# A two-layer transformer on one core: the gMLP's spatial weights get a buffer of their own and are loaded and transposed during the first FFN, the first slice's blocks stand two units apart, and the identity is loaded first

## The edit

The spatial weights get a buffer of their own (`g_wsT`, allocated below the FFN's memory) that takes the load as well as the transposed result, in place. The load is planned behind the third slice of the first FFN and waits for no engine any more, except that GpSimd issues it after the bias store and the first load of `post_g`; the four transposes follow in the plan with low priority. The waits for the FFN's last matmul, the rotary table and the bias store move from the load to the first gelu that writes `g_v`, and `mix` waits for the last transposed group. The first slice of the first FFN goes from lag 5 to lag 2. ScalarE's queue issues the identity before the gain rows.

```diff
+        spatial = ExitStack()
+        wsT = sb("g_wsT", [P, 16, P], F32, spatial)
         setup = ExitStack()
...
             g_v = sb("g_v", [P, NB, 2 * D], F32, scope)
-            wsT = sb("g_wsT", [P, 16, P], F32, scope)
...
-        ws_nat = g_v[:, 0, :].rearrange("p (g c) -> p g c", g=16)
+        spatial.close()
...
-                g = Group(("silu", f, s), nT, n_arrival(f"f{f}"), items, None if s == 0 and f else 5)
+                g = Group(("silu", f, s), nT, n_arrival(f"f{f}"), items, 5 if s else None if f else 2)
...
                 if s == 0 and post is not None:
                     plan.emit(("post_load", f"f{f}"))
+                if s == 2 and f == 0:
+                    plan.emit(("ws_load",))
+                    plan.chain(2, plan.seen("ws_load"), *[("ws_turn", q) for q in range(4)], low=True)
...
-        plan.emit(("ws_load",))
-        plan.chain(2, plan.seen("ws_load"), *[("ws_turn", q) for q in range(4)])
-
         def gv_items(s0):
             def items(b):
-                first = [plan.seen("ws_turn", 3), ("gelu", "V", s0, b)]
+                first = [("gelu", "V", s0, b)]
...
             def ws_turn(q):
                 e.wait_ge(ws_in.sem, ws_in.after("ws"))
-                transpose(("ws", q), [ws_nat[:, 4 * q + k, :] for k in range(4)])
+                transpose(("ws", q), [wsT[:, 4 * q + k, :] for k in range(4)])
 
             def mix(b, s0):
+                if b == 0 and s0 == 0:
+                    e.wait_ge(tbank.sem(("ws", 3)), tbank.emptied(("ws", 3)))
...
         def act_program(e):
+            e.dma_start(cst[:, 0:P], d["c_packed"][:, 0:P]).then_inc(ident_in.sem, ident_in.mark("ident"))
             e.dma_start(rows[0:n_first, :], flat(d[gains[0][0]]).rearrange("(r p) -> r p", p=P)).then_inc(gain0_in.sem, gain0_in.mark("gain0"))
-            e.dma_start(cst[:, 0:P], d["c_packed"][:, 0:P]).then_inc(ident_in.sem, ident_in.mark("ident"))
...
                     if b == 0:
-                        e.wait_ge(turned_out.sem, turned_out.after(("ws", 3)))
+                        e.wait_ge(unit_used.sem, unit_used.after((groups["down", 0].units[-1], 1)))
+                        e.wait_ge(act_out.sem, act_out.after("rope"))
+                        e.wait_ge(bias_out.sem, bias_out.all())
...
             def ws_load():
-                e.wait_ge(unit_used.sem, unit_used.after((groups["down", 0].units[-1], 1)))
-                e.wait_ge(act_out.sem, act_out.after("rope"))
-                e.wait_ge(bias_out.sem, bias_out.all())
-                e.dma_start(ws_nat, d["gmlp_w_s"][0].rearrange("g t c -> t g c")).then_inc(ws_in.sem, ws_in.mark("ws"))
+                e.dma_start(wsT[:, :, :], d["gmlp_w_s"][0].rearrange("g t c -> t g c")).then_inc(ws_in.sem, ws_in.mark("ws"))
```

## What the kernel has to compute

```python
def swiglu(n, w_gate, w_up, w_down):
    return (jax.nn.silu(n @ w_gate) * (n @ w_up)) @ w_down

def gmlp_mixer(n, w_in, ln_g, ln_b, w_s, b_s, w_out):
    b, s, _ = n.shape
    z = jax.nn.gelu(n @ w_in)
    u, v = jnp.split(z, 2, axis=-1)
    v = layer_norm(v, ln_g, ln_b)
    v = v.reshape(b, s // CHUNK, CHUNK, GMLP_GROUPS, GMLP_GROUP_DIM)
    causal = jnp.tril(jnp.ones((CHUNK, CHUNK), dtype=w_s.dtype))
    w = w_s * causal
    sv = jnp.einsum('gtc,bncgd->bntgd', w, v) + jnp.transpose(b_s)[None, None, :, :, None]
    return (u * sv.reshape(b, s, GMLP_HALF)) @ w_out

def first_block(...):
    ...
    for layer in range(DEPTH):
        f = swiglu(rms_norm(h, ffn_pre_g[layer, 0]), ffn_w_gate[layer, 0], ffn_w_up[layer, 0], ffn_w_down[layer, 0])
        h = h + 0.5 * rms_norm(f, ffn_post_g[layer, 0])
        n = rms_norm(h, mix_pre_g[layer])
        if layer < N_A_LAYERS:
            m = gmlp_mixer(n, gmlp_w_in[layer], ...)
        ...
```

## Where the time went without the edit

| what | value |
|---|---|
| time, median of 3 runs | 1651.86 us (1651.04 to 1653.71) |
| the profiled execution's own time | 1652.49 us |
| its span in the profile | 1650.7 us |
| TensorE (PE) busy | 1596.9 us, 97% of the span |
| VectorE (DVE) busy | 965.9 us, 59% |
| ScalarE (ACT) busy | 777.0 us, 47% |
| GpSimd (POOL) busy | 76.9 us, 5% |
| DMA | 285.16 MB, mean 173 GB/s |

### One profiled run, no edit

How to read it: one execution, slowest core, us unless ns; L and a number is a source line. 1 busy time by engine, 2 the same in 40 slices (tenths; PEclk the granted TensorE clock), 3 DMA queues, 4 the chain that set the end, 5 groups by cost and what they waited for, 6 DMA issues and landing times.

```text
span 1650.7 us, 19832 instructions
## 1 busy us (share of the span) xinstructions
PE 1596.9 (97%) x7758; PEld 1314.5 (80%) x7758; DVE 965.9 (59%) x1247; ACT 777.0 (47%) x1021; POOL 76.9 (5%) x127
## 2 busy tenths in 40 slices
PE   7999979999999899999989999999999889999998
PEld 5888868888888788887868888888887667888887
DVE  6554567656563765536666563755447876665543
ACT  5444444455452544536545452644446435454431
POOL 2000011000000100001000000000002210000000
PEclk9999989999999899999999999999999989999999
DMA  7654546556564555544346564565455332655541
GB/s 253 210 187 169 185 156 215 203 168 206 177 204 147 166 174 183 198 160 147 121 140 206 185 197 158 175 201 191 166 184 147 116 114 83 226 178 190 179 169 74
DMA packets 129996, 285.16 MB, mean 173 GB/s; under 512 B 15522, under 2 KB 30112, under 8 KB 129904
## 3 DMA queue, kind: packets, MB, share of 16 engines
q1 hardware_dynamic: 126784, 275.37, 49.7%
q0 software_dynamic: 2640, 7.59, 1.7%
q10 hardware_dynamic: 480, 0.93, 0.2%
HBM read 282.78 MB, written 1.06 MB: 172 GB/s over the span
## 4 chain that ended last, share of the span: by engine, by line
PE 82%; issue 11%; DVE 4%; ACT 1%; DMA 1%; POOL 1%; SPq 0%; DVEq 0%; POOLq 0%; ACTq 0%
PE ps L956 25%; PE ps L958 25%; PE ps L957 25%; PE ps L946 4%; DVE w_lo L1467 1%; PE ps L1173 1%; DMA g_v<-in_gmlp_w_s 1%; PE ps L1026 0%; PE ps L1143 0%; PE ps L1139 0%; DMA w_raw<-in_ffn_w_up 0%; PE ps L1126 0%; POOL stat L2012 0%; DVE stat L1742 0%; PE ps L1136 0%
## 5 line engine op out<-in xcount | busy, mean ns | idle before, releaser
L1467 DVE TENSOR_TENSOR w_lo<-w_raw,w_hi 128x1024 fp32r<-128x1024 f32 (+2 forms) x525 | 630.4, 1217 | 428.3 <-ACT w_hi L1240 423.4
L1240 ACT ACTIVATE w_hi<-w_raw 128x1024 fp32r<-128x1024 f32 (+2 forms) x525 | 546.6, 1053 | 480.5 <-PE ps L958 454.0
L956 PE MATMUL ps<-w_hi,nT_hi 128*128 128x512 f32 (+2 forms) x1504 | 581.8, 387 | 19.3 <-DVE w_lo L1467 11.4
L958 PE MATMUL ps<-w_hi,nT_lo 128*128 128x512 f32 (+2 forms) x1504 | 569.1, 378 | 0.0
L957 PE MATMUL ps<-w_lo,nT_hi 128*128 128x512 f32 (+2 forms) x1504 | 568.1, 378 | 0.0
L956 PEld LDWEIGHTS ps<-w_hi,nT_hi 128*128 128x128 f32 x1504 | 287.1, 191 | 74.6 <-DVE w_lo L1467 15.9
L958 PEld LDWEIGHTS ps<-w_hi,nT_lo 128*128 128x128 f32 x1504 | 286.9, 191 | 53.0
L957 PEld LDWEIGHTS ps<-w_lo,nT_hi 128*128 128x128 f32 x1504 | 287.4, 191 | 47.7
L956 PE MATMUL ps<-w_hi,f_hT_hi 128*128 128x512 f32 x528 | 209.3, 396 | 0.0
L958 PE MATMUL ps<-w_hi,f_hT_lo 128*128 128x512 f32 x528 | 208.4, 395 | 0.0
L957 PE MATMUL ps<-w_lo,f_hT_hi 128*128 128x512 f32 x528 | 208.2, 394 | 0.0
(11 more groups left out here) (289 smaller groups left out, 1028.0 us busy)
## 6 DMA issues: line engine op xcount, KB each, us to landing
w_raw<-in_ffn_w_gate SPq DMA_DIRECT2D x264, 256.0 KB, 3.0
w_raw<-in_ffn_w_up SPq DMA_DIRECT2D x264, 256.0 KB, 3.5
w_raw<-in_ffn_w_down SPq DMA_DIRECT2D x132, 512.0 KB, 3.9
w_raw<-in_w_in SPq DMA_DIRECT2D x36, 512.0 KB, 3.6
w_raw<-in_gmlp_w_in SPq DMA_DIRECT2D x32, 512.0 KB, 4.9
w_raw<-in_gmlp_w_out SPq DMA_DIRECT2D x16, 512.0 KB, 4.5
w_raw<-in_mla_w_o SPq DMA_DIRECT2D x8, 512.0 KB, 4.1
w_raw<-in_w_out SPq DMA_DIRECT2D x8, 512.0 KB, 4.6
```

What stands on the lines that cost most here:

```text
L956: e.matmul(dst, x[0], w[0], start=start, stop=False, skip_group_check=True)
L958: return e.matmul(dst, x[1], w[0], start=False, stop=stop, skip_group_check=True)
L1240: e.activation(w_hi[:, j % SPLIT, 0:a * w], w_raw[:, j % RAW, 0:a * w], ACT.Copy).then_inc(hi_made.sem, hi_made.mark(j))
L1467: e.tensor_tensor(w_lo[:, j % SPLIT, 0:a * w], w_raw[:, j % RAW, 0:a * w], hi.bitcast(F32), ALU.subtract).then_inc(lo_made.sem, lo_made.ma ...
```

## Timing with the edit

Faster: a run takes 1.0% less time than it did.

| | before | after |
|---|---|---|
| time, median | 1651.99 us | 1635.49 us |
| ratio, 95% interval | | 0.9898 (0.9881 to 0.9915) |
| span in the profile | 1650.7 us | 1633.7 us |
| TensorE busy | 1596.9 us | 1592.1 us |

The account below looks back on a forecast made before the run. The prediction took TensorE, busy 97% of the span, as the bound. Its gain was 12.2 (stall) + 2.5 (start) - 1.5 (VectorE) = 13.2 us, giving 1638.6 us, between 1634.0 and 1644.0; faster 0.95.

Parts of the forecast that it names:

- The stall's price: Behind the first FFN: TensorE's 9.3 us wait for the spatial load plus 2.9 us lost to slow clock, 12.2 us saved.
- the transposes only move: Spatial weights' transposes, moved from behind the first FFN: their own TensorE work only changes place, with no separate gain or cost.
- The start: First FFN's first slice: lag 2 fills TensorE's holes, at most 4.5 us; 2.5 counted after next slice and spatial load.
- The deduction for VectorE: Without the stall, VectorE must do residual, second block's norm and weight splits while TensorE runs: 1.5 us taken off.
- The rival, a starved weight stream: Spatial load starves weights for 10.3 us, clock falls 2.9, block 1's preparations delay splits: 1655.7 us; slower had chance 0.02.
- The identity's place: Identity issued before the gain rows on ScalarE's queue: worth a few tenths of a us at most.

## Looking back

### Why the prediction was right, and which of its terms were not

**The main cause of the gain is that TensorE no longer stands, in its fixed order, behind a transfer that has just been issued.** Before, the transposes of the spatial weights came next after the first FFN, and the load they needed could only leave when the FFN's last matmul freed the memory: TensorE stood still for 9.3 us and then ran 5.2 us at a granted clock of 0.50, that is at 1.2 GHz (window of the trace before, columns as in the windows above):

```profile
218.20:223.40 5.20, 5.20 (x15) 4.23 (x16) 3.37 (x6) 0.00 (x0) 0.94 (x3) 0.50 0.00 0
```

With the load early and the transposes left at their old place, the kernel took 1635.15 us; with the load as late as before and the transposes one group of units later, 1635.85 us (the kernel before, measured beside these two, took 1653.05); the whole change took 1635.49 us, before 1651.99. Either cure suffices, so it was neither the lateness of the load nor the place of the transposes alone, but the two next to each other. In both, the buffer of its own and the rest of the change are kept; whether the old shared buffer could have served was not tried. The Trainium skill ("PSUM — Partial Sum Buffer", section "Engine vs sequencer instructions") states that matmuls start in program order; the trace agrees, since the matmuls behind the first transposes, whose operands had all been written by 211.8 us, started only at 218.96 us, after them.

**The stall's price was about right.** The prediction put 12.2 us on it, 9.3 of waiting and 2.9 of slow clock. With the transposes at the same place and only the load moved, the stretch from the FFN's end to the first matmul with the spatial weights fell from 71.7 to 59.8 us, by 11.8 (of unrounded times); less the 9.3 that leaves 2.5 us for the slow clock, close to the 2.6 that 5.2 us at half the clock lose. Part of the closeness is luck: with lag 2 (block 1 two units behind block 0) as the only change the same stall remained, and measured against that trace its price is 10.5 us. The prediction said that the transposes only move, and no run shows otherwise: they cost TensorE 1.5 us inside the FFN and 1.8 behind it, in one trace each, and the medians of the two places are 1635.49 and 1635.15 us.

**The start was mis-sized.** The prediction said that lag 2 could win at most 4.5 us, and counted 2.5, on the ground that the next slice would start sooner on the same weight stream and that the spatial load would take transfer time from it. Lag 2 won 5.3 us from the first large matmul to the FFN's end when it was the only change (191.00 us against 196.28), and 4.8 when it alone was taken out of the changed kernel (198.14 against 193.35). The bound was too low by a wait of 0.5 us ahead of the 20 us at which its window began: the 3.2 us of waits for low parts and 1.9 us of slow clock make 5.1. And nothing was given back. By the medians lag 2 is worth more, 6.5 and 6.4 us; in the traces the excess lies outside this stretch (the first large matmul 0.86 us later in the one, 1.3 us less between the FFN's end and the first spatial matmul in the other), and that it is an effect of the lag is not shown. With the spatial load under way (9.7 us, DMA engines 0.92 busy) TensorE worked all 9.7 us. The prediction took a high busy share of the DMA engines for a shortage. The thing to read was whether the splits wait for weights to land, and the trace before had it: between 41 and 60 us ScalarE, which makes the high parts, waited 6.8 us for TensorE to free split units and never for a landing weight, while the weight queue waited 13.7 us for a free raw buffer.

```profile
ACT w_hi L1240 <- PE ps L958: 6.8, 3, 4.4
...
SPq L2049 <- DVE w_lo L1467: 13.7, 8, 4.5
```

**The deduction for VectorE was wrong.** The prediction took off 1.5 us because VectorE has the residual, the norm and the splits to do behind the FFN while TensorE now runs on. TensorE has no gap there at all, and VectorE is busy 8.19 and 7.53 us of each 10. Even with the masks of the four transposed groups put there too (the load early, the transposes behind the FFN) it was busy 7.92 and 8.00 us of 10 and TensorE did not wait.

**The rival, a starved weight stream, did not happen, but it is no fiction.** The prediction let the kernel come out slower if the spatial load held up the weights for its full 10.3 us. With the same load issued at 7.9 us, when no split units stood ahead of TensorE, the fourth unit's split began 4.3 us later, TensorE waited 2.0 us for low parts, and its stretch to the FFN's end grew by 1.8 us, in one trace; the median of 1636.76 us is not clear of the changed kernel's. The prediction had the load leave right behind the load of `post_g`; it left behind the bias store at 46.59 us. TensorE had no wait for low parts behind it there, nor where it left at 38.81 us, with the lag of 5 put back.

**The identity's place showed no gain.** The first transpose waited for the gain rows until 5.9 us instead of for the identity until 5.7, and the first large matmul began at 11.27 us instead of 11.25. The kernel with the identity first but lag 5 has the waits of before. The move was not timed by itself.

The sum, by the traces: 11.8 us for the stall and its slow clock, 0.3 between the two places of the transposes (within what two traces differ by), and 4.5 for lag 2 in this pair of runs (196.28 - 193.35 = 2.9, and 1.5 for the transposes that now lie in that stretch) make the 16.6 us by which the first matmul with the spatial weights comes earlier. The forecast of 1638.6 us erred by 3.1 us, mainly from the two deductions that did not come true: 2.0 us off the start and 1.5 for VectorE. Without them the prediction's own terms, 12.2 and 4.5, make 16.7 us beside the 16.5 measured; the two mechanisms were right, and the width of the range, not the deductions, kept the measured time inside it.

### What to carry to other kernels

On an engine that keeps its order, look at what stands directly behind an item that waits for a transfer: either issue the transfer earlier, for which it needs memory that is free, or put enough independent work between issue and use; each alone cured this stall. Before you charge a moved transfer for contention, read whether the consumers of the stream that it would disturb wait for that stream's data. Here they did not at 46.6 us, and the load was free; they did at the start, and it cost some 1.8 us. That the stream's queue waits for buffers is not enough to go by: it did so in both places. Where a stream of operands starts cold, use every operand that has arrived for all its consumers soon: with block 1 two units behind block 0 instead of five, TensorE had work while the next weights were split.

### What the runs showed of the hardware that I had not expected

The 1 MB load took 9.7 to 12.9 us from issue to landing wherever it was put, also when it left beside a stream whose queue was waiting for buffers. The Trainium skill ("DMA: Bandwidth & Descriptors", section "Anatomy of one DMA — SWDGE (gpsimd) path") gives 2.0 us plus the bytes over 436 GB/s for one such transfer, an estimate of 4.4 us here; the measurement, beside a running weight stream, is more than twice that.

The slow clock behind the same stall was not equally long: 5.2 us in the kernel before (218.2 to 223.4 us at 0.50) after a wait of 9.29 us, but some 2.9 us with lag 2 alone (from 212.52 to about 215.4, at 0.50; behind it the matmuls went from 0.63 to 0.39 us) after a wait of 9.02. What a stall costs beyond itself can so be read from one trace only to about 1 us (11.8 us for the whole in one, 70.4 - 59.8 = 10.5 in the other, of unrounded times).

The first weights did not land at the same time in every profiled execution: the first large matmul began between 11.13 and 12.13 us. Differences of that size between two traces are no effect of an edit until a stretch that begins behind that moment shows them.
